# A third row group of an FFN's gate and up weights by Strassen products, and the last down groups in ring order

**Profiler page.** One profiled execution on the slowest core, in us unless ns is written; L12 is line 12 of the kernel. 1 busy time (PEld: TensorE's weight loads), 2 busy tenths in 40 slices (PEclk: granted clock), 3 DMA queues, 4 the chain that ended last, 5 costly groups with the idle time before them and its releaser, 6 DMA issues.

```text
span 2052.8 us, 24901 instructions
## 1 busy us (share of the span) xinstructions
PE 1991.1 (97%) x10054; PEld 1696.8 (83%) x10054; DVE 1468.4 (72%) x1628; ACT 1078.4 (53%) x1036; POOL 223.5 (11%) x187
## 2 busy tenths in 40 slices
PE   8999899999999999999799999999999999999996
PEld 7999788888888888888688998888888888888875
DVE  7999886767677667776476774577776677776754
ACT  5888645454455545554345553455545554555442
POOL 0555100110000000001010000001000100001001
PEclk9999999999999999999999999999999999999998
DMA  8999364989998899898454434488998899988971
GB/s 273 263 263 260 118 211 142 260 233 256 275 263 226 222 256 271 260 240 218 175 168 145 136 136 165 162 224 247 273 252 220 239 252 278 260 223 224 257 240 50
DMA packets 253509, 453.37 MB, mean 221 GB/s; under 512 B 18388, under 2 KB 60124, under 8 KB 251100
## 3 DMA queue, kind: packets, MB, share of 16 engines
q1 hardware_dynamic: 207648, 349.73, 48.5%
q0 software_dynamic: 44256, 98.57, 27.9%
q10 hardware_dynamic: 1500, 3.61, 0.5%
HBM read 435.10 MB, written 2.10 MB: 213 GB/s over the span
## 4 chain that ended last, share of the span: by engine, by line
PE 83%; DMA 8%; DVE 4%; ACT 2%; issue 2%; SPq 0%; POOL 0%; ACTq 0%; DVEq 0%; POOLq 0%
PE ps L1603 80%; DMA raw<-in_conv_w_pw_dram 4%; DMA w_lo<-raw 3%; DVE w_lo L1054 2%; PE ps L1844 1%; DMA raw<-in_ffn_w_up_dram 1%; ACT w_lo L705 1%; ACT w_hi L850 1%; PE ps L2066 0%; PE ps L2067 0%; PE ps L2047 0%; DMA resid<-in_x_dram 0%; SPq L510 0%; PE ps L1653 0%; DVE w_lo L1049 0%
## 5 line engine op out<-in xcount | busy, mean ns | idle before, releaser
L1054 DVE TENSOR_TENSOR w_lo<-raw,w_hi 128x2048 fp32r<-128x2048 f32 x264 | 601.6, 2288 | 290.2 <-ACT w_hi L850 289.8
L850 ACT ACTIVATE w_hi<-raw 128x2048 fp32r<-128x2048 f32 x264 | 500.6, 1915 | 482.8 <-PE ps L1603 218.8
L1603 PE MATMUL ps<-w_hi,x_hi 128*128 128x512 f32 x1328 | 518.3, 390 | 2.2 <-DVE x_lo L1239 1.3
L1603 PE MATMUL ps<-w_hi,x_lo 128*128 128x512 f32 x1328 | 516.8, 389 | 0.0
L1603 PE MATMUL ps<-w_lo,x_hi 128*128 128x512 f32 x1328 | 516.7, 389 | 0.0
L1603 PE MATMUL ps<-w_hi,a_hi 128*128 128x512 f32 (+1 forms) x768 | 295.3, 385 | 12.7 <-DVE resid L1365 12.5
L1603 PEld LDWEIGHTS ps<-w_hi,x_hi 128*128 128x128 f32 x1328 | 249.3, 188 | 56.0 <-DVE x_lo L1081 1.4
L1603 PE MATMUL ps<-w_lo,a_hi 128*128 128x512 f32 (+1 forms) x768 | 294.2, 383 | 0.0
L1603 PE MATMUL ps<-w_hi,a_lo 128*128 128x512 f32 (+1 forms) x768 | 293.7, 382 | 0.0
L1603 PEld LDWEIGHTS ps<-w_hi,x_lo 128*128 128x128 f32 x1328 | 249.2, 188 | 52.0
L1603 PEld LDWEIGHTS ps<-w_lo,x_hi 128*128 128x128 f32 x1328 | 249.3, 188 | 51.4
(11 more groups left out here) (210 smaller groups left out, 2396.1 us busy)
## 6 DMA issues: line engine op xcount, KB each, us to landing
raw<-in_ffn_w_gate_dram SPq DMA_DIRECT2D x68, 1024.0 KB, 9.4
raw<-in_ffn_w_up_dram SPq DMA_DIRECT2D x66, 1024.0 KB, 7.3
raw<-in_ffn_w_up_dram POOLq DMA_DIRECT2D x60, 1024.0 KB, 8.8
raw<-in_ffn_w_down_dram SPq DMA_DIRECT2D x50, 1024.0 KB, 5.8
row_bc<-in_ffn_w_down_dram SPq DMA_DIRECT2D x38, 1024.0 KB, 8.0
raw<-in_conv_w_pw_dram SPq DMA_DIRECT2D x64, 512.0 KB
raw<-in_ffn_w_gate_dram POOLq DMA_DIRECT2D x20, 1024.0 KB, 9.8
row_bc<-in_ffn_w_gate_dram SPq DMA_DIRECT2D x20, 1024.0 KB, 6.8
```

The source lines that it names most:

```text
L850: act.activation(f_w_tile(w_hi, l, q), f_raw_tile(l, q), ACT.Copy).then_inc(f_hi_done, 1)
L1054: dve.tensor_tensor(f_w_tile(w_lo, l, q), f_raw_tile(l, q), hi32(f_w_tile(w_hi, l, q)), ALU.subtract).then_inc(f_lo_done, 1)
L1603: ins = pe.matmul(dst, lhsT, rhs, start=first and n == 0, stop=last and n == len(pairs) - 1, skip_group_check=skip)
```

**Old kernel.**

| what | value |
|---|---|
| time, median of 3 | 2060.59 us (2058.3 to 2062.18) |
| profiled execution | 2054.65 us, span 2052.8 us |
| TensorE matmul busy over the span | 1991.1 us, 97% |
| VectorE, ScalarE busy over the span | 1468.4 us (72%), 1078.4 us (53%) |
| read from HBM | 435.10 MB, 213 GB/s over the span |
| 700 to 860 us (FFN of layer 0): TensorE, VectorE, ScalarE busy | 160.00, 115.63, 82.09 us |
| the same stretch: granted TensorE clock, DMA share, rate | 1.00, 0.91, 253 GB/s |

**Reference program.**

```python
D_MODEL, SEQ, DEPTH, D_FF = 2048, 256, 2, 5632

def swiglu(h, w_gate, w_up, w_down):
    return (jax.nn.silu(h @ w_gate) * (h @ w_up)) @ w_down

def reference(x, positions, ...):
    h = x
    for i in range(DEPTH):
        y = rmsnorm(h, attn_norm_g[i])
        ...                      # conv_module for i = 0, mla for i = 1
        h = h + y
        h = h + swiglu(rmsnorm(h, ffn_norm_g[i]), ffn_w_gate[i], ffn_w_up[i], ffn_w_down[i])
    return rmsnorm(h, final_norm_g)
```

**Modification.** Rows 1024 to 1535 of gate and up are split into two blocks of 256 rows, and the plain groups G2 and U2 give way to seven Strassen products of such blocks, in four groups R1 to R4 that go through the same rings. Gate's 512 rows are loaded into `raw` slot 2 (R1), up's into two new buffers, `b12` and `b22`. The sums of weights (`t1_and_t3`, `t1_lo_and_t2`, `t2_lo_and_t4`) are made in place by VectorE, as 128x1024 operations, and R2, R3 and R4 take them from there; the sums of the activations for these rows are made once in each layer (`x2_sums`). The products add to the same PSUM banks as Q1 to Q7. The gate's sigmoid on ScalarE and its product on VectorE become one Silu on ScalarE. The slots in `raw` and the order of loads are dealt anew, and the last four down groups take the ring's slots (`q % RING`).

```diff
-Q1, Q3, Q5, D0, D1, Q6, D2, Q7, D3, Q2, G2, Q4, G3, U2, U3 = range(15)
+Q1, Q3, Q5, D0, D1, Q6, D2, Q7, D3, Q2, Q4, G3, U3, R1, R2, R3, R4 = range(17)
 DOWN = (D0, D1, D2, D3)
-ORDER = (Q1, Q3, Q5, D0, D1, Q6, D2, Q7, D3, Q2, G2, Q4, G3, U2, U3)
-ORDER_LAST = (Q1, Q3, Q5, D0, D1, Q6, Q2, Q7, G2, G3, Q4, U2, U3, D2, D3)
-F_CHUNK = 15
+ORDER = (Q1, R1, Q3, Q5, D0, R2, D1, Q6, D2, Q7, Q2, R3, D3, Q4, R4, G3, U3)
+ORDER_LAST = (Q1, R1, Q3, Q5, D0, R2, D1, Q6, Q2, Q7, R3, G3, Q4, R4, U3, D2, D3)
+F_CHUNK = 17
 F_FIRST = 2 * KG
 F_LAST = F_FIRST + F_CHUNK * (FC - 1)
 F_ALL = F_LAST + CC
-F_RAW = {Q1: 0, Q5: 0, Q6: 0, Q4: 0, Q3: 1, Q7: 1, D0: 4, D1: 2, D2: 3, D3: 4, Q2: 2, G2: 3, G3: 4, U2: 2, U3: 3}
-F_RAW_LAST = {**F_RAW, D0: 4, D1: 2, Q2: 3, G2: 4, G3: 2, U2: 3, U3: 4, D2: 2, D3: 3}
+F_RAW = {Q1: 0, Q5: 0, Q6: 0, Q4: 0, Q3: 1, Q7: 1, R1: 2, R2: 2, R4: 2, R3: 5, D0: 3, D1: 4, D2: 3, Q2: 4, D3: 3, G3: 4,
+         U3: 3}
+F_RAW_LAST = {**F_RAW, Q2: 3, G3: 4, U3: 3, D2: 4, D3: 1}
+F_RAW_DOWN = (0, 2, 3, 1)
...
 def f_w(q):
-    return q % RING if q < F_LAST else q - F_LAST
+    return q % RING
...
+                def part_up(c):
+                    if c > 1:
+                        wait_f_lo(sp, l, f_pos(c - 1, R3))
+                    elif l == 0:
+                        sp.wait_ge(conv_tr, TT * HALVES)
+                    else:
+                        sp.wait_ge(group_used, G_WO)
+                    rows = tile_rows(wu, slice(2 * GK, 3 * GK), slice(CH * c, CH * c + CH))
+                    for n, dst in ((0, b12), (1, b22)):
+                        sp.dma_start(dst.rearrange("p (k n) -> p k n", k=2), rows[:, 2 * n:2 * n + 2, :]).then_inc(b2_in, 16)
+                def last_down(n):
+                    f_load(F_LAST + n, w_of(l, DOWN[n], FC))
                 part(1, Q1)
-                part(1, Q3)
-                for p in (D0, D1, D2):
+                part_up(1)
+                for p in (Q3, R1, D0, D1):
                     part(1, p)
                 for c in range(1, FC - 1):
-                    for p in (D3, Q2, G2):
+                    for p in (D2, Q2, D3):
                         part(c, p)
                     part(c + 1, Q3)
-                    for p in (G3, U2, U3):
-                        part(c, p)
-                    part(c + 1, Q1)
-                    for p in (D0, D1, D2 if c < FC - 2 else Q2):
+                    part(c, G3)
+                    part_up(c + 1)
+                    part(c, U3)
+                    for p in (Q1, R1, D1, D0):
                         part(c + 1, p)
-                def last_down(n):
-                    f_load(F_LAST + n, w_of(l, DOWN[n], FC))
                 c = FC - 1
-                for p in (G2, G3, U2):
+                for p in (Q2, G3, D3, U3, D2):
                     part(c, p)
-                last_down(1)
-                part(c, U3)
-                last_down(0)
-                part(c, D2)
-                part(c, D3)
-                last_down(2)
-                last_down(3)
+                for n in (0, 1, 2, 3):
+                    last_down(n)
...
-                def gate_sig(c):
+                def gate_silu(c):
                     for t in range(TT):
                         if c > 0 and t == 0:
                             act.wait_ge(tile0_done, 2 * chunk_no(l, c) + 1)
                         else:
-                            wait_f_used(act, l, KG - 1 if c == 0 else max(f_pos(c, G3), f_pos(c, Q4)))
-                        act.activation(ff_sig[:, t, :], ps[:, t, :], ACT.Sigmoid,
-                                       scale=rstd[:, t:t + 1]).then_inc(ff_sig_done, 1)
+                            wait_f_used(act, l, KG - 1 if c == 0 else max(f_pos(c, G3), f_pos(c, R4)))
+                        if FC * l + c > 0:
+                            act.wait_ge(ff_tr, 2 * (FC * l + c))
+                        act.activation(ff_h[:, t, :], ps[:, t, :], ACT.Silu,
+                                       scale=rstd[:, t:t + 1]).then_inc(ff_silu_done, 1)
...
+                def t1_hi(c):
+                    q = f_pos(c, R2)
+                    act.wait_ge(t_sum, 4 * chunk_no(l, c) + 1)
+                    w_free(q)
+                    act.activation(f_w_tile(w_hi, l, q)[:, 0:PAIR], f_raw_tile(l, q)[:, 0:PAIR], ACT.Copy).then_inc(t1_hi_done, 1)
...
+                        parts_hi(c, Q2)
+                        q5_out(c)
+                        parts_hi(c, Q7)
+                        pair_hi(c, R3)
+                        parts_hi(c, G3, Q4)
+                        t4_hi(c)
                         q167_out(c)
-                        parts_hi(c, G3, Q4, U2, U3)
-                        gate_sig(c)
-                        parts_hi(c, D2, D3)
-                        f_hi(l, f_next(c, 0))
+                        parts_hi(c, U3, D2, D3)
+                        gate_silu(c)
+                        f_hi(l, F_LAST)
                         if l == 1:
-                            wait_f_lo(act, l, f_pos(c, U3))
+                            wait_f_lo(act, l, f_pos(c, D2))
                             act.dma_start(row_bc[:, :], final_norm_g.rearrange("(a d) -> a d", a=1).to_broadcast([P, D])
                                           ).then_inc(final_g_in, 16)
-                    f_hi(l, f_next(c, 1))
-                    if c < FC - 1:
-                        f_hi(l, f_next(c, 2))
+                        f_hi(l, F_LAST + 1)
...
-                def gate_mul(c):
-                    for t in range(TT):
-                        dve.wait_ge(ff_sig_done, 2 * (FC * l + c) + t + 1)
-                        dve.scalar_tensor_tensor(ff_h[:, t, :], ps[:, t, :], rstd[:, t:t + 1], ff_sig[:, t, :],
-                                                 ALU.mult, ALU.mult).then_inc(ff_h_done, 1)
...
+                def x2_sums():
+                    k0 = 2 * GK
+                    a11, a12 = x2_sum[:, 0:2, 0:P], x2_sum[:, 2:4, 0:P]
+                    a21, a22 = x2_sum[:, 0:2, P:S], x2_sum[:, 2:4, P:S]
+                    s1, s2, s3, s4 = [s.rearrange("p (k s) -> p k s", k=2) for s in s2_sum]
+                    dve.wait_ge(xlo_done, norm_counts((2, 5)[l]) + 3 * GK)
+                    dve.wait_ge(s_sum_done, l + 1)
+                    link(dve.tensor_tensor(x2_sum, hi32(x_hi[:, k0:k0 + GK, :]), hi32(x_lo[:, k0:k0 + GK, :]), ALU.add))
+                    link(dve.tensor_tensor(s1, a21, a22, ALU.subtract))
+                    link(dve.tensor_tensor(s2, s1, a11, ALU.subtract))
+                    link(dve.tensor_tensor(s3, a11, a21, ALU.subtract))
+                    dve.tensor_tensor(s4, s2, a12, ALU.add).then_inc(s2_sum_done, 1)
...
+                def pair_lo(c, p):
+                    q = f_pos(c, p)
+                    wh, wl, x = f_w_tile(w_hi, l, q), f_w_tile(w_lo, l, q), f_raw_tile(l, f_pos(c, R1))
+                    one, two = (x[:, 0:PAIR], b22) if p == R1 else (b12, x[:, PAIR:])
+                    dve.wait_ge(f_hi_done, F_ALL * l + q + 1)
+                    dve.tensor_tensor(wl[:, 0:PAIR], one, hi32(wh[:, 0:PAIR]), ALU.subtract)
+                    dve.tensor_tensor(wl[:, PAIR:], two, hi32(wh[:, PAIR:]), ALU.subtract).then_inc(f_lo_done, 1)
+                def t1_and_t3(c):
+                    x = f_raw_tile(l, f_pos(c, R1))
+                    wait_f_lo(dve, l, f_pos(c, R1))
+                    dve.tensor_tensor(x[:, 0:PAIR], x[:, 0:PAIR], b12, ALU.add).then_inc(t_sum, 1)
+                    dve.wait_ge(t_sum, 4 * chunk_no(l, c) + 1)
+                    dve.tensor_tensor(b12, b12, b22, ALU.add).then_inc(t_sum, 1)
+                def t1_lo_and_t2(c):
+                    q = f_pos(c, R2)
+                    x = f_raw_tile(l, q)
+                    dve.wait_ge(t1_hi_done, chunk_no(l, c) + 1)
+                    link(dve.tensor_tensor(f_w_tile(w_lo, l, q)[:, 0:PAIR], x[:, 0:PAIR],
+                                           hi32(f_w_tile(w_hi, l, q)[:, 0:PAIR]), ALU.subtract))
+                    dve.tensor_tensor(x[:, 0:PAIR], x[:, 0:PAIR], b22, ALU.add).then_inc(t_sum, 1)
+                def t2_lo_and_t4(c):
+                    q = f_pos(c, R2)
+                    x = f_raw_tile(l, q)
+                    dve.wait_ge(f_hi_done, F_ALL * l + q + 1)
+                    dve.tensor_tensor(f_w_tile(w_lo, l, q)[:, PAIR:], x[:, 0:PAIR],
+                                      hi32(f_w_tile(w_hi, l, q)[:, PAIR:]), ALU.subtract).then_inc(f_lo_done, 1)
+                    wait_f_lo(dve, l, q)
+                    dve.tensor_tensor(x[:, 0:PAIR], x[:, 0:PAIR], x[:, PAIR:], ALU.add).then_inc(t_sum, 1)
...
+                    parts_lo(c, D0)
+                    t1_lo_and_t2(c)
                     hidden(c - 1)
+                    t2_lo_and_t4(c)
+                    parts_lo(c, D1, Q6)
+                    add(0, f_pos(c, D0))
                     if c < FC - 1:
-                        parts_lo(c, Q6, D2)
-                        add(0, f_pos(c, D0))
-                        parts_lo(c, Q7)
```

(245 more changed lines are left out.)

29 lines of the change are left out of this document (17 added, 12 removed).

**Outcome.** The kernel now needs 2.2% less time.

| what | before | after |
|---|---|---|
| time, median of 4 runs | 2059.45 us (2058.18 to 2062.18) | 2013.68 us (2011.57 to 2017.19) |
| ratio | | 0.9778, 95% interval 0.976 to 0.9796 |
| profiled execution, span | 2054.65, 2052.8 us | 2013.22, 2011.4 us |
| matmul records | 10054 | 9934 |
| VectorE busy share of the span | 72% | 81% |

The kernel is 2.2% faster.

What follows compares the result with a forecast made beforehand. The prediction took TensorE to set the time in the FFN chunks. Its terms summed as 2060.6 - 27 - 22 + 3 = 2014 us, range 2004 to 2038 us.

Steps and rivals of the forecast that it cites:

- Step 1: FFN chunks of both layers: six matmuls less per chunk, 1.34 us each chunk, 27 us over ten chunks in each layer.
- Step 2: End of each layer: TensorE's waits in last hidden block and first last down group, 23.9 us; 20 to 24 us gone.
- Step 3: VectorE in each chunk: 6.5 us more work, some 52 of 62 us, its extra steps mostly finding slack in the four-slot ring.
- The allowance of 3 us: Added cost, 2 to 4 us, for new waits from VectorE's extra steps and the extra sums at each FFN's start.
- the way to the other side: Pair buffer or VectorE's longer queue 4 us late in each of 20 chunks: about 2090 us; slower given 0.09.

**Why the sum came out right and one of its steps did not.**

**The cause.** The kernel became 2.2% faster (2059.45 to 2013.68 us) for two reasons that add up: 120 matmuls less in stretches where TensorE never waits, about 27 us, and the last down groups in ring order (they go on through the ring's four slots, and do not start again at slot 0), which took TensorE's pauses from the end of layer 1, about 17 us. With ring order alone the kernel before took 2043.0 us; with the changed kernel's last down groups back in their old slots it took 2033.49 us. Against the full change these are 29 and 20 us more, each about the size of the part that is missing. The Silu, the dealing of slots and the order of loads were not run by themselves. That they add little to the chunks is read from the traces: TensorE was busy for the whole chunk before and after, and six matmuls less account for what a chunk lost.

**Step 1, six matmuls less in each of 20 chunks, 27 us: held.** Eight chunks took 507.8 us before and 497.3 and 496.9 after in the two layers, 1.31 and 1.36 us a chunk, so about 26.7 us in 20. The price of one matmul was taken from the chunk's period over its instructions (0.223 us), not from the mean duration of its record (0.39 us), which overlaps with the next one's; by the record's mean the gain would have been forecast at 47 us.

**Step 2, 20 to 24 us of waits gone at the two layers' ends: the waits went, but the sum priced both ends alike, and that was wrong.** The reason given was right: the splits of the last down groups waited for slots that TensorE had yet to use, ahead of work that TensorE needed, and in ring order they do not (0.67 and 0.23 us of waiting in place of 9.28 and 10.39). But the two ends are not alike.

- At the end of layer 0 the next stage's weight groups take over the same slots. With ring order its first group follows the third last down group instead of the first one. Its split waited 12.49 us with VectorE's residual sums behind it, and TensorE got two new waits, of 11.3 us together, for the 11.9 us that it was spared. In the kernel before with ring order alone, the stretch from chunk 10 of layer 0 to chunk 1 of layer 1 stayed at 483.7 us to the tenth. The step that failed is this one: who takes the slots next was not followed.
- At the end of layer 1 no stage follows, and the gain was more than the waits: 17.0 us with ring order alone, against 11.9 us of waits. The rest is the clock. In the 5 us behind the first pause the granted clock was 0.50, that is 1.2 of 2.4 GHz, and matmuls started 0.43 us apart instead of 0.23; without the pauses it stayed at 1.00 to TensorE's last matmul. The Trainium skill (TensorE: Matmul & The Clock Gate, Part 1: The HAM clock gate) lists these two states of the array's clock and says that idleness brings the lower one back; the trace agrees, with 0.50 behind a pause of 5.7 us and 1.00 where there was none.

So of the 22 us in the sum the change got 17 to 19: 17 at one end and 0 to 2 at the other. That an order of queues and not the slot itself cost the rest was shown in two steps, both with ring order kept. With VectorE's residual sums put ahead of the waiting split the kernel took 2006.99 us, and a wait of 5.1 us remained, for the second 512 columns of the next stage's activations: their high part stood on ScalarE behind a weight copy that waited for its slot, their low part on VectorE behind that weight group's split. With both queues put in another order, and not one instruction less, it took 1997.04 us, the waits there were gone, and the clock stayed at 1.00.

**Step 3, VectorE's added work fits: held.** Forecast were 52 of 62 us for each chunk, measured are 52.37 of 62.12, and TensorE does not wait once in chunks 2 to 9 of layer 0, with the DMA engines at 0.92. The half operations were put at half of 2.28 us, 1.14; they took 1.22. The sum still came out at 52, in part because neighbouring records overlap: one behind the other the half operations start 1.13 to 1.26 us apart. The Trainium skill (VectorE: DVE Perf Modes, The TRN2 errata) gives (N + 151) cycles at 0.96 GHz for a float32 sum of N elements in each partition, which by estimate is 1.22 us for 1024 and 2.29 for 2048. The trace agrees, with 1.22 and 2.29 us: by its record half the size took more than half.

**The allowance of 3 us and the way to the other side.** The 3 us were for new waits from VectorE's added work and for the extra sums at each FFN's start. Of such waits one came, 1.24 us at the start of layer 0's FFN (before 0.28); from the residual sum that ends the mixer to the end of chunk 1 the changed kernel gained 0.35 us in layer 0 and 1.07 in layer 1, where six matmuls less should give 1.34 each, so the two starts cost about 1.3 us. The large new waits, 11.3 us at the handover from layer 0's FFN to layer 1, came from ring order and were in no term. The rival, the pair buffer or VectorE coming 4 us late in each chunk, did not happen: chunk after chunk is 62.1 us, one of them 62.6. That the sum, 2014 us (2014.6 by its terms), lies within 1 us of the median is partly luck: layer 1's end gave back more than its waits, layer 0's end less, the two errors were of opposite sign, and what was still short by then, 3 to 5 us, is about what the unspent allowance and the spread between runs make up.

**What to carry to other kernels.**

When groups move to other slots of a ring, follow each slot into the next stage: who takes it, and what stands behind the instruction that waits for it. In these traces each engine took its instructions in the order of its queue: the residual sums came only behind a split that had waited 12.49 us. So a split that waits for a slot should stand behind the sums that TensorE needs first; here the order of two queues alone was worth some 16 us. Where TensorE never waits, price one matmul by the period of its loop, not by its record's duration.

**What was not expected of the hardware.**

A pause of TensorE cost more than its length. At the end of layer 1 two pauses of 5.7 and 6.2 us cost 17.0 us, since matmuls at a granted clock of 0.50, 0.43 us apart instead of 0.23, followed each; at the handover from layer 0's FFN to layer 1, 11.3 us of waits cost 15.0. And VectorE busy for 84% and the DMA engines for 92% of a chunk, in order and through rings of four slots, still left TensorE without a single wait in eight chunks.
